# The remainder half of the attention scores: a 64-row stationary in place of a zero-padded 128-row one

### What does this kernel compute?

```python
q = rmsnorm(qkv[:, :, 0], g_q)          # 16 heads, HEAD_DIM = 64
k = rmsnorm(qkv[:, :, 1], g_k)
...
s = jnp.einsum('bdnqhe,bdnkhe->bdnhqk', qb, kb) * (HEAD_DIM ** -0.5) + bias
s = jnp.where(valid[None, None, :, None], s, MASK_VALUE)
```

### What does the change do?

The matmul with the keys' remainder takes as its stationary only the 64 partitions that hold the high part of the queries, and as its moving operand only the 64 partitions that hold the remainder of the keys. The zero halves are needed no more: the four memsets go, and the two heads of a pair share one tile of remainders (tiles 8 and 9 in place of 8, 9, 14 and 15). For head 0 of a pair it is partitions 0 to 63, for head 1 partitions 64 to 127. The number of matmuls, their columns and their order stay.

```diff
-KREST = ((8, 9), (14, 15))
+KREST = 8
...
-        assert QT + 4 <= KTILE and KTILE + 4 <= PT
-        assert all(MIX + PAIRS <= k < VT or VT + TB <= k < PT for pair in KREST for k in pair)
+        assert QT + 4 <= KTILE and KTILE + 4 <= PT and KREST + 2 <= VT
...
-                        nc.vector.tensor_tensor(bl[half(h), KREST[parity][h], :], kg[half(h), :],
+                        nc.vector.tensor_tensor(bl[half(h), KREST + parity, :], kg[half(h), :],
                                                 plain(bh[half(h), KTILE + 2 * parity + h, :]),
                                                 ALU.subtract).then_inc(s_ql, 1)
...
-            for parity in range(2):
-                for h in range(2):
-                    nc.vector.memset(plain(bl[half(1 - h), KREST[parity][h], :]), 0.0)
             dve.wait_ge(s_rstd, 3)
...
-                both, rest_k = bh[:, QT + 2 * parity + h, :], bl[:, KREST[parity][h], :]
+                both, hi, rest_k = bh[:, QT + 2 * parity + h, :], bh[half(h), QT + 2 * parity + h, :], \
+                    bl[half(h), KREST + parity, :]
                 for n, (b, at, w) in enumerate(PACK):
                     if n < 2 and not first:
                         pe.wait_ge(s_ptl, head * 2 + (n - 1))
                     q = slice(b * P, (b + 1) * P)
                     mm(spt[:, at:at + w], both[:, q], bh[:, KTILE + 2 * parity + h, 0:w], start=True, stop=False)
-                    last = mm(spt[:, at:at + w], both[:, q], rest_k[:, 0:w], start=False, stop=True)
+                    last = mm(spt[:, at:at + w], hi[:, q], rest_k[:, 0:w], start=False, stop=True)
                 last.then_inc(s_s, 1)
```

### Where does the old version spend its time?

One profiled execution on the slowest core, in us unless ns is written; L12 is line 12 of the kernel. 1 busy time (PEld: TensorE's weight loads), 2 busy tenths in 40 slices (PEclk: granted clock), 3 DMA queues, 4 the chain that ended last, 5 costly groups with the idle time before them and its releaser, 6 DMA issues.

```text
span 1150.2 us, 16027 instructions
## 1 busy us (share of the span) xinstructions
PE 1129.6 (98%) x5222; PEld 935.6 (81%) x5222; DVE 592.5 (52%) x1046; ACT 511.4 (44%) x750; POOL 522.3 (45%) x220
## 2 busy tenths in 40 slices
PE   8999999999999999999999999989999999999998
PEld 5788888888888888888888888868888888888887
DVE  6875755445445412236777777776445445450000
ACT  5323444444444433335666666544444444342221
POOL 3544534443443566653333333134443444547663
PEclk9999999999999999999999999999999999999999
DMA  7232323322322233332222222222323323224332
GB/s 244 87 116 74 116 70 108 109 91 91 108 83 85 68 103 93 100 119 73 75 74 75 75 86 93 65 73 80 121 81 102 100 84 108 83 61 112 94 95 84
DMA packets 35900, 108.11 MB, mean 94 GB/s; under 512 B 4192, under 2 KB 4192, under 8 KB 35872
## 3 DMA queue, kind: packets, MB, share of 16 engines
q1 hardware_dynamic: 33536, 103.49, 28.6%
q10 hardware_dynamic: 2336, 4.24, 1.3%
HBM read 105.57 MB, written 2.15 MB: 94 GB/s over the span
## 4 chain that ended last, share of the span: by engine, by line
PE 93%; DVE 4%; issue 1%; ACT 1%; DMA 1%; SPq 0%; DVEq 0%; ACTq 0%
PE bank L1022 20%; PE bank L1024 20%; PE bank L1023 20%; PE spt L1022 9%; PE spt L1023 9%; PE spt L1024 9%; PE spt L1208 2%; PE bank L1274 1%; DVE acc L720 1%; PE obank L1226 1%; DVE guess L694 1%; PE bank L1303 1%; DMA x<-xt 1%; PE spt L1198 0%; PE spt L1197 0%
## 5 line engine op out<-in xcount | busy, mean ns | idle before, releaser
L407 POOL TENSOR_TENSOR wl<-raw,wh 128x1024 fp32r<-128x1024 f32 x214 | 518.8, 2429 | 603.8 <-ACT wh L428 603.4
L1022 PE MATMUL bank<-xh,wh 128*128 128x512 f32 x1024 | 404.1, 395 | 1.9 <-DVE wl L732 1.9
L1024 PE MATMUL bank<-xh,wl 128*128 128x512 f32 x1024 | 399.9, 391 | 0.0
L1023 PE MATMUL bank<-xl,wh 128*128 128x512 f32 x1024 | 399.3, 390 | 0.0
L428 ACT ACTIVATE wh<-raw 128x1024 fp32r<-128x1024 f32 x215 | 224.7, 1050 | 129.1 <-PE spt L1024 124.6
L1022 PEld LDWEIGHTS bank<-xh,wh 128*128 128x128 f32 x1024 | 192.6, 188 | 42.5 <-DVE wl L732 2.8
L1024 PEld LDWEIGHTS bank<-xh,wl 128*128 128x128 f32 x1024 | 192.5, 188 | 40.5
L1023 PEld LDWEIGHTS bank<-xl,wh 128*128 128x128 f32 x1024 | 192.8, 188 | 38.4
L845 DVE TENSOR_TENSOR work<-bank,rstd 128x512 f32<-128x512 f32 x88 | 60.7, 691 | 238.2 <-PE bank L1024 238.2
L1022 PE MATMUL spt<-bh,wh 128*128 128x512 f32 x448 | 175.3, 391 | 4.5 <-DVE x L816 4.1
L1023 PE MATMUL spt<-bl,wh 128*128 128x512 f32 x448 | 174.8, 390 | 0.0
(11 more groups left out here) (132 smaller groups left out, 877.5 us busy)
## 6 DMA issues: line engine op xcount, KB each, us to landing
raw<-w_up SPq DMA_DIRECT2D x88, 512.0 KB, 3.3
raw<-w_down SPq DMA_DIRECT2D x32, 384.0 KB, 3.1
raw<-w_down SPq DMA_DIRECT2D x32, 320.0 KB, 2.9
raw<-w_qkv SPq DMA_DIRECT2D x16, 512.0 KB, 3.6
raw<-w_in SPq DMA_DIRECT2D x15, 512.0 KB, 3.3
raw<-w_out SPq DMA_DIRECT2D x8, 512.0 KB, 3.2
raw<-w_qkv SPq DMA_DIRECT2D x16, 256.0 KB, 2.8
work<-bias_rows ACTq DMA_DIRECT2D x16, 256.0 KB, 3.4
```

The lines of the kernel that those rows point to most:

```text
L407: nc.gpsimd.tensor_tensor(wl[s][:], raw[s][:], plain(wh[s][:]), ALU.subtract).then_inc(s_lo, 1)
L1022: mm(dst, wh[s][:, w], hi, start=first, stop=False)
L1023: mm(dst, wh[s][:, w], lo, start=False, stop=False)
L1024: return mm(dst, wl[s][:, w], hi, start=False, stop=last)
```

### What were the times without the change?

| | before |
|---|---|
| median of 3 runs | 1153.55 us (1152.02 to 1155.33) |
| the profiled execution's own time | 1152.02 us |
| its span in the profile | 1150.2 us |
| granted TensorE clock, mean | 0.997 of full speed |
| TensorE busy / VectorE / ScalarE / GpSimd | 98% / 52% / 44% / 45% |
| score matmuls, lines 1197 and 1198 | 64 each, from 539.0 to 744.8 us |
| the four memsets of line 999 | 485 ns each, from 520.4 to 522.2 us |

### Did it help?

Slower: a run takes 2.6% more time than it did.

The changed kernel took 1183.74 us (median of 4 runs, 1181.03 to 1186.0) against 1152.78 us for the kernel before in the same comparison: 31.0 us slower (ratio 1.026, 95% interval 1.0242 to 1.0276).

A forecast was written before the change was run, and what follows sets the result against it. TensorE was taken to bound the kernel, busy for 98% of the span. To 1153.3 us, 128 changes of shape at some 0.14 us add 18 us, with the dropped memsets worth little: 1171.5 us, range 1153 to 1183.

The forecast's parts named there:

- what bounds it, and the sign: Whole kernel: TensorE, busy 98% of the span, sets the pace; slower at chance 0.75, same 0.2, faster 0.05.
- 128 changes of shape: Score calls: each of 64 remainder matmuls has a 64-row stationary between two of 128 rows; 13 to 37 us in all.
- The single 32-row stationary: Stretch at 28.98: the 32-row matmul follows 0.33 us later, pace 0.23; read as 0.10 to about 0.29 us a change.
- the price of a change: At each switch of stationary rows in the score calls: array empties, weight load exposed; some 0.14 us, 18 us in sum.
- the lower bound: Price of each shape change in the score calls: at least 0.10 us, 13 us for 128.
- a longer call adds to the end directly, in all 16 calls: Calls of score_blocks: eight matmuls back to back in the chain, 1.26 us; any change of pace adds to the end 16 times.
- the forecast of 18 us: Score calls: 128 changes of shape at some 0.14 us each add 18 us, giving 1171.5 us.
- the prediction's own upper bound of 37 us: Score calls: 128 changes of shape at no more than about 0.29 us each.

### Why the prediction had the direction and missed the size

**The main cause** of the 31.0 us is the alternation of 64-row and 128-row stationaries: where one stands next to the other, TensorE no longer loads weights ahead. With 64-row stationaries in the calls of one head of each pair alone (head 0), 64 changes of shape, the kernel took 1165.26 us, 11.4 us more than before: 0.18 us a change. With the same 64-row matmuls grouped, so that a call has two changes instead of eight, the whole change cost only 5.7 us (1159.56 against 1153.89), some falls of the clock included. So it is the alternation that costs, not the 64 rows. Of the 31.0 us about 15 are the changes of shape themselves, less what passes behind a wait; the other 15 to 16 are falls of TensorE's granted clock, which came where the slowed score calls stand directly behind a stretch of two-column matmuls.

**Right: what bounds it, and the sign.** The prediction took TensorE's matmuls as what sets the pace, and the change as 128 changes of shape at which the array empties and the load of weights is exposed. The traces bear it out: a call of four blocks went from 1.26 to 2.53 us and the outputs behind it from 1.23 to 1.42; the load that ran one matmul ahead now starts together with its matmul. How much of the 0.18 us is the emptying and how much the load (0.18 to 0.19 us long) is not told apart. The Trainium skill's page TensorEngine Tiling (Array Packing), section Key Properties, says that a change of tiling mode drains the engine; the trace agrees, with 0.18 us a change. The single 32-row stationary near the start of the kernel before was a good witness: 0.10 to 0.29 us a change was read from it, and the measured price lies near the middle.

**Wrong in size: the price of a change.** The prediction took 0.14 us, nearer the lower bound, without a row that spoke for it; it is 0.18. All 128 changes cost 16 calls x 1.45 us (1.27 in the call, 0.19 in the outputs behind it, by the chain of waits) = 23 us, where 18 were forecast.

**Wrong: that a longer call adds to the end directly, in all 16 calls.** For the calls of head 0 that holds. Seven of the eight of head 1 stand between the statistics of the norms and the transposes that need VectorE's answer, and there TensorE waited 1.0 us in each of seven stages. A longer call of head 1 passes behind that wait: with head 1 changed alone, a stage without a fall of the clock grew by 0.19 us, not by 1.45. Seven times 1.2 to 1.3 us are hidden, 8 to 9 us. The view of waits of the kernel before showed the seven waits (7.1 us). So did the chain itself, of which the prediction read a call of head 0 alone: from the statistics (L1274) to the transposes (L1303) it goes through VectorE, and no score matmul of these seven calls is on it; of the 16 calls nine are. One of the seven:

```profile
631.93 1.69 PE bank L1274 x16
633.63 0.02 issue
633.65 0.19 DVE small L942
...
637.22 0.70 DVE work L989
637.92 0.04 issue
637.97 0.66 PE bank L1303 x4
```

**Missed: the clock.** The prediction had no term for it. In the changed kernel the granted clock falls from 2.4 to 1.2 GHz at calls of head 1, six times in the profiled execution and for 34 us in all, and slows what runs then, the full matmuls of the projection too. What TensorE did ahead of a fall: sixteen matmuls of two columns, and directly behind them the matmuls of a slow score call, each held up by its own load. Neither brought the clock down by itself: with 64 rows in head 0 alone, the calls behind the two-column matmuls are the fast ones, and the clock never fell in the attention. With six projection matmuls put between those two, and every change of shape kept, no call of the profiled execution saw a fall and the kernel took 1168.63 us, 15 us less than the changed kernel. The Trainium skill's page TensorE: Matmul & The Clock Gate (Part 1) has a gate with a half rate and a full rate; the windows agree, with 0.50 in the middle of a fall and 1.00 elsewhere.

**The sum.** 23 us of changes, less 8 to 9 us hidden behind the waits for VectorE, is 14 to 15 us; the kernel with the moved projection matmuls, whose profiled execution has no fall, shows 14.7. The falls add 15 to 16: 31 us in all. That the forecast of 18 us came near the sum without the clock was luck, as two misses went against each other. The measured time lies just above the upper end of the range, 1183 us; the prediction's own upper bound of 37 us for the changes would have reached 1190, and neither had the clock in it.

**Left open.** The falls of the clock are longer in all with both heads changed (34 us at half clock) than with head 1 alone (20 us). Why the calls of head 0 matter for that wasn't tried; nor whether two 64-row stationaries in different halves of the partitions would load ahead of each other. The move of the six projection matmuls put them behind the two-column matmuls and took them away ahead of these; which of the two keeps the clock up wasn't tried apart. Four memsets fewer on VectorE weren't tried by themselves; TensorE was busy while they ran.

### What carries over to other kernels?

A stationary padded with zeros to the shape of its neighbours can be faster than a smaller one: on TensorE a half-height matmul saved no time here, and each change between 64 and 128 rows cost 0.18 us. Where two shapes are needed, group the matmuls by shape, and count the changes, not the matmuls. When a change slows a stretch of small matmuls, ask both what wait it hides and whether it stands next to another stretch of small matmuls, where the granted clock may fall; here six full matmuls between the two kept it up.

### What did the runs show of the hardware that was not expected?

- A 64-row load of weights took 0.18 us, as long as one of 128 rows (0.19).
- The granted clock fell in the middle of a stretch in which the profile counts TensorE as busy throughout (2.20 of 2.20 us from 676.80 on): the share of busy time didn't announce it.
- Moving six projection matmuls from ahead of sixteen two-column matmuls, a stretch of 1.7 us, to behind them, with no other change, was worth 15 us.
